# Running the norm chains of several token tiles in turns, as generators, in a two-layer encoder trunk

## The edit

The three helpers (statistics, norm ahead, norm behind with residual) get twins that are generators. `run_chains` keeps up to five of them active and steps each once per round, so the program order becomes an interleaving of the tiles: one projection chunk of each tile per round, then two squares of each tile per round, then the roots, then the reciprocals, and so on. It is used for the output projection with its two norms, for the norm at the end of a layer together with what follows it (the next layer's first norm, or the store of the output), and for the norms at the start of an item, where the second halo now comes last. Squares go through four scratch buffers, the root is written in place in PSUM, and the bank of the statistics is held from the first sum to the last scaling.

```diff
+        def g_rstd(src_fn, n):
+            b1 = yield from g_hold(1)
+            for c in range(8):
+                ap, keys = src_fn(c)
+                si = 14 + (sq_ctr[0] % 4)
+                sq_ctr[0] += 1
+                sq = scr(si, BF16, n)
+                ACT("activation", keys, scrk(si), out=sq, in_=ap, func=AF.Square)
+                PE("matmul", scrk(si) + KC, psk(b1), out=PSt[:, b1, 0:n], lhsT=onesm, rhs=sq,
+                   start=(c == 0), stop=(c == 7))
+                if c % 2 == 1:
+                    yield
+            ACT("activation", psk(b1) + KC, psk(b1), out=PSt[:, b1, 0:n], in_=PSt[:, b1, 0:n], func=AF.Sqrt,
+                bias=epsc, scale=1.0)
+            yield
+            DVE("reciprocal", psk(b1), psk(b1), out=PSt[:, b1, 0:n], in_=PSt[:, b1, 0:n])
+            yield
+            return b1
+
+        def g_prenorm(l, w, a, b, src_fn):
+            n = b - a
+            b2 = yield from g_rstd(src_fn, n)
+            for c in range(8):
+                ap, keys = src_fn(c)
+                DVE("scalar_tensor_tensor", keys + psk(b2) + KC, bk("H", [c], a, b),
+                    out=Ht[:, c, a:b], in0=ap, scalar=cpc(B_G + (l * 4 + w) * 8 + c), in1=PSt[:, b2, 0:n],
+                    op0=ALU.mult, op1=ALU.mult)
+                if c == 3:
+                    yield
+            release(b2)
+
+        def g_postnorm(l, w, a, b, Ybuf, yname):
...
+            b2 = yield from g_rstd(ysrc, n)
...
+            release(b2)
+
+        def run_chains(gens, max_active=5):
+            pending = list(gens)
+            active = []
+            while pending or active:
+                while pending and len(active) < max_active:
+                    active.append(pending.pop(0))
+                for g_ in list(active):
+                    try:
+                        next(g_)
+                    except StopIteration:
+                        active.remove(g_)
...
-            for (a, b) in c_tiles:
+            def g_wout_chain(a, b):
                 for op_ in range(2):
                     for c4 in range(4):
                         c = op_ * 4 + c4
                         bnk = fm_proj(wslots[op_], c4 * 1024, 8, lambda k, a=a, b=b: Mv[:, k, a - 128:b - 128], a, b,
                                       bk("M", range(8), a, b))
                         evac_copy(Yv[:, c, a - 128:b - 128], PSt[:, bnk, 0:b - a], psk(bnk), bk("Y", [c], a, b))
-                postnorm_residual(l, 1, a, b, Yv, "Y")
-                prenorm(l, 2, a, b, xsrc(a, b))
+                        yield
+                yield from g_postnorm(l, 1, a, b, Yv, "Y")
+                yield from g_prenorm(l, 2, a, b, xsrc(a, b))
+            run_chains([g_wout_chain(a, b) for (a, b) in c_tiles])
...
-            for ti, (a, b) in enumerate(c_tiles):
-                postnorm_residual(l, 3, a, b, Y2, "Y2")
+            def g_p9_chain(ti, a, b):
+                yield from g_postnorm(l, 3, a, b, Y2, "Y2")
                 if after_p9 is not None:
-                    after_p9(ti, a, b)
+                    yield from after_p9(ti, a, b)
+            run_chains([g_p9_chain(ti, a, b) for ti, (a, b) in enumerate(c_tiles)])
...
-                prenorm(0, 0, 0, 128, hsrc0)
-                prenorm(0, 0, 1408, 1536, hsrc1)
...
-                for (a, b) in tiles_of(128, 1408):
-                    prenorm(0, 0, a, b, xsrc(a, b))
+                run_chains([g_prenorm(0, 0, 0, 128, hsrc0)] +
+                           [g_prenorm(0, 0, a, b, xsrc(a, b)) for (a, b) in tiles_of(128, 1408)] +
+                           [g_prenorm(0, 0, 1408, 1536, hsrc1)])
...
-                layer(it, 0, 0, 1536, 128, 1408, gbase)
-                for (a, b) in tiles_of(128, 1408):
-                    prenorm(1, 0, a, b, xsrc(a, b))
+
+                def l2_pre(ti, a, b):
+                    yield from g_prenorm(1, 0, a, b, xsrc(a, b))
+                layer(it, 0, 0, 1536, 128, 1408, gbase, after_p9=l2_pre)
```

More of the change, by code:

```diff
@@ L393, in postnorm_residual, with g_hold @@
                         out=xs, in0=xs, in1=PSt[:, tms[cp_], 0:n], op=ALU.add)
+        def g_hold(nb):
+            bb = try_hold(nb)
+            while bb is None:
+                yield
+                bb = try_hold(nb)
+            return bb
+        sq_ctr = [0]
+        def g_rstd(src_fn, n):
[16 more added lines that the diff above has]
+            return b1
@@ new lines, in g_postnorm, with ysrc @@
+        def g_postnorm(l, w, a, b, Ybuf, yname):
+            n = b - a
+            def ysrc(c):
+                return Ybuf[:, c, a - 128:b - 128], bk(yname, [c], a, b)
+            b2 = yield from g_rstd(ysrc, n)
+            tms = {}
+            for c in range(9):
+                if c < 8:
+                    tb = nbank()
+                    while tb in [v for k_, v in tms.items() if k_ >= c - 1]:
+                        tb = nbank()
+                    tms[c] = tb
+                    DVE("scalar_tensor_tensor", bk(yname, [c], a, b) + psk(b2) + KC, psk(tb),
+                        out=PSt[:, tb, 0:n], in0=Ybuf[:, c, a - 128:b - 128], scalar=cpc(B_G + (l * 4 + w) * 8 + c),
+                        in1=PSt[:, b2, 0:n], op0=ALU.mult, op1=ALU.mult)
+                if c >= 1:
+                    cp_ = c - 1
+                    xs = Xt[:, cp_, a - 128:b - 128]
+                    DVE("tensor_tensor", psk(tms[cp_]) + bk("X", [cp_], a, b), bk("X", [cp_], a, b),
+                        out=xs, in0=xs, in1=PSt[:, tms[cp_], 0:n], op=ALU.add)
+            release(b2)
@@ L808, in store_tile @@
                           r=bk("X", range(8), a, b))
+                    return
+                    yield
                 layer(it, 1, 128, 1408, 256, 1280, gbase + NPIECE, after_p9=store_tile)
```

## The computation

```python
for l in range(DEPTH):                      # DEPTH = 2, D_MODEL = 1024
    h = rms_norm(x, norm_mix_pre[l])
    z = h @ w_in[l]
    branches = (short_conv, pool, spatial_gating, windowed_gqa)(z)
    merged = sum(sigmoid(h @ w_gate[l, i] + b_gate[l, i]) * (br @ w_branch[l, i]) for i, br in enumerate(branches))
    x = x + rms_norm(merged @ w_out[l], norm_mix_post[l])
    h = rms_norm(x, norm_ffn_pre[l])
    a, g = jnp.split(h @ w_ffn_in[l], 2, axis=-1)
    x = x + rms_norm((silu(a) * g) @ w_ffn_out[l], norm_ffn_post[l])
# rms_norm(x, gain): x * rsqrt(mean(x*x) + 1e-6) * gain
```

## Baseline

| | |
|---|---|
| Time, median of 2 runs | 10012.18 us (9801.65 to 10222.71) |
| Time of the profiled execution | 9806.89 us |
| Its span, slowest core (all cores) | 9805.1 us (9774.2 to 9805.1) |
| PE busy | 7738.7 us, 79% |
| DVE busy | 3819.1 us, 39% |
| ACT busy | 2856.3 us, 29% |
| Mean granted TensorE clock | 0.855 to 0.859 on the eight cores |
| Chain that ended last | PE 70%, DVE 15%, issue 7%, ACT 5%, DMA 2% |

### Profiler output for the unedited kernel

One profiled execution on the slowest core, in us unless ns is written; L12 is line 12 of the kernel. 1 busy time (PEld: TensorE's weight loads), 2 busy tenths in 40 slices (PEclk: granted clock), 3 DMA queues, 4 the chain that ended last, 5 costly groups with the idle time before them and its releaser, 6 DMA issues.

```text
span 9805.1 us, 115204 instructions; the slowest of 8 cores (9774.2 to 9805.1 us)
## 1 busy us (share of the span) xinstructions
PE 7738.7 (79%) x37464; PEld 3671.6 (37%) x38136; DVE 3819.1 (39%) x6997; ACT 2856.3 (29%) x5989; POOL 267.8 (3%) x511
## 2 busy tenths in 40 slices
PE   5887787789788678958958877867897886788688
PEld 2444333344333234523424443323453332344233
DVE  3334432533443444253253344334324334442532
ACT  3322321332232243133133223213312322431331
POOL 0000000000000000000000000000000000000000
PEclk9888888799888778968978888877998897789789
DMA  2222134022123312303422221341232233123033
GB/s 61 34 48 49 28 56 101 11 50 54 35 47 57 78 24 48 64 13 59 71 54 42 49 43 30 58 93 17 46 56 34 50 57 74 27 45 61 14 60 67
DMA packets 117556, 481.00 MB, mean 49 GB/s; under 512 B 8816, under 2 KB 27376, under 8 KB 92400
## 3 DMA queue, kind: packets, MB, share of 16 engines
q0 software_dynamic: 73008, 410.22, 24.1%
q1 hardware_dynamic: 43968, 63.38, 2.1%
HBM read 858.59 MB, written 25.17 MB: 90 GB/s over the span
## 4 chain that ended last, share of the span: by engine, by line
PE 70%; DVE 15%; issue 7%; ACT 5%; DMA 2%; DVEq 0%; another core or an unknown queue 0%; SPq 0%; ACTq 0%
PE PS L154 70%; DVE PS L154 8%; ACT SCR L154 4%; DVE H L154 2%; DVE SCR L154 2%; DMA SCR<-xin 1%; DVE SM L154 1%; DVE R L154 1%; DMA yout<-X 1%; DVE X L154 1%; ACT R L154 1%; DVEq L152 0%; ACT L154 0%; SPq L154 0%
## 5 line engine op out<-in xcount | busy, mean ns | idle before, releaser
L154 PE MATMUL PS<-H,WR 128*128 128x512 bf16 (+1 forms) x21509 | 4571.1, 366 | 241.8 <-DVE H L154 183.9
L154 PEld LDWEIGHTS PS<-H,WR 128*128 128x128 bf16 x21984 | 2173.6, 99 | 2434.4 <-issue 395.0
L154 PE MATMUL PS<-R,WR 128*128 128x512 bf16 (+1 forms) x8970 | 1967.3, 363 | 29.4 <-DVE H L154 19.3
L154 PE MATMUL PS<-SCR,CB 128*128 128x512 bf16 (+2 forms) x2257 | 919.6, 430 | 1287.4 <-ACT SCR L154 604.6
L154 PEld LDWEIGHTS PS<-R,WR 128*128 128x128 bf16 x9120 | 904.4, 99 | 929.4 <-issue 61.4
L154 DVE TENSOR_TENSOR SCR<-SCR,PS 128x512 bf16<-128x512 f32 (+1 forms) x960 | 609.2, 635 | 1553.1 <-ACT SCR L154 1437.5
L154 ACT ACTIVATE SCR<-PS 128x512 f32<-128x512 f32 (+3 forms) x906 | 525.4, 580 | 1932.3 <-PE PS L154 1773.3
L154 DVE TENSOR_TENSOR R<-SCR,PS 128x512 bf16<-128x512 f32 (+1 forms) x660 | 418.8, 634 | 1624.2 <-PE PS L154 1570.5
L154 ACT ACTIVATE SCR<-PS,CP 128x512 f32<-128x512 f32 (+1 forms) x960 | 618.5, 644 | 1325.4 <-PE PS L154 1272.3
L154 ACT ACTIVATE R<-PS 128x512 bf16<-128x512 f32 (+4 forms) x1062 | 480.2, 460 | 1689.2 <-PE PS L154 1652.0
L154 PEld LDWEIGHTS PS<-SCR,CB 128*128 128x128 bf16 x2304 | 230.4, 102 | 1842.2 <-issue 1741.1
(11 more groups left out here) (43 smaller groups left out, 2921.2 us busy)
## 6 DMA issues: line engine op xcount, KB each, us to landing
WR<-wst POOLq DMA_DIRECT2D x192, 1024.0 KB, 8.9
WR<-wst POOLq DMA_DIRECT2D x192, 640.0 KB, 6.6
WR<-wst POOLq DMA_DIRECT2D x96, 704.0 KB, 6.7
X<-xin SPq DMA_DIRECT2D x12, 2048.0 KB, 15.9
yout<-X SPq DMA_DIRECT2D x12, 2048.0 KB, 8.1
WR<-wst POOLq DMA_DIRECT2D x24, 512.0 KB, 5.2
X<-xin SPq DMA_DIRECT2D x6, 1024.0 KB, 14.9
SCR<-xin SPq DMA_DIRECT2D x12, 512.0 KB, 9.6
```

The costliest lines, as they stand in the source:

```text
L154: ins = getattr(h, name)(**kw)
```

## A guess before measuring

VectorE and latency were taken to set the pace in the norm stages, PE elsewhere. Stage losses of 62 us per item, 372 for six, gave about 10,180 us, trimmed to 10,150, between 9,960 and 10,280.

## Timing with the edit

Change in run time: +1.8%.

The changed kernel is slower by 1.8%: 1.0177 times the time before, 95% interval 1.0133 to 1.0221, so whether it is above or below 2% is not settled. Its executions took 9,974.66 us at the least (median of 11: 10,694.92), those of the kernel before 9,801.65 at the least (median of 10: 10,270.51).

What follows compares the result with a forecast made beforehand.

Steps and rivals of the forecast that it cites:

- the mechanism: Norm stages: chains run in lockstep, so projections bunch without norm work for DVE, then norms follow with nothing for PE.
- the price of the bunched squares: Projection of layer 0: 24 squares at 0.61 us and less, 13 us; squares of X behind the residual scaling, 9 us.
- the allowance for four buffers: Whole kernel: a little taken off the sum of about 10,180 us for four square buffers and fewer cold matmuls, giving 10,150.
- item start, with the last store: Item start: all five chains' squares precede DVE work and tiles finish together, +11 us; layer 1's last store about 3 later.
- projection, layer 0: Output projection with its norms, 2.5 tiles: bunched terms add to 118 us against 99, +19 per item.
- layer end, layer 0: End of layer 0: squares of all tiles come before the first reciprocal and again before the norm of X, +15 us.
- projection, layer 1: Output projection of layer 1 with two tiles: +14 us per item, by the terms used for layer 0.
- mixers: Outside the norm stages: PE is nearly full and nothing changes there.
- its two terms for squares: Projection of layer 0: 24 squares 13 us; squares of X 9 us, followed by the root, 1 us.
- by the same terms: Layer 1's projection, priced like layer 0's: bunched projections, squares, roots, reciprocals, residual scaling, X's squares, first tile's scaling; +14 us.
- The held bank: Projection of layer 0: a tile's first sum waits for its own last scaling, leaving 9 us of X's squares behind it.
- The strongest way to the other side: Projection stages: waits of 9.2 us (PE) and about 6 (DVE) paid once per stage; 15 us less each, about 9,620.

## Review

### Why the prediction had the direction and missed the size

The forecast was 10,150 us, 345 more than the 9,805 of the profiled execution before; measured were 1.8%, some 170 us more. The direction and the mechanism were right, the size was double. The forecast gave "slower by over 2%" a chance of 0.75; the measured interval, 1.3 to 2.2%, leaves that open.

**The main cause of the outcome is the interleaved order, and it costs 200 us.** Two kernels with the same helpers and the same choice of banks, one with the tiles' chains in lockstep and one with them one after another, took 9,896.9 and 9,696.5 us on core 1. The chains have the same steps, so stepping them in rounds puts all projections first and all norms behind them. Before, the reciprocal and the scaling of H of one tile (3.4 and 6.7 us) ran beside the next tile's projection (15.7 us); in lockstep PE has 192 projection matmuls in one piece, then waits. At the layer end, where there is nothing to project, lockstep puts the squares of all tiles ahead of the first reciprocal, and VectorE waits 16.3 us there instead of 5.1. By stage, item start costs 10.7 us more in lockstep, the projection of layer 0 14.4, the layer end 8.7, the projection of layer 1 1.4. In layer 1 lockstep also delays the first FFN matmul, by 10.5 us (83.7 us after the first projection matmul instead of 73.2), but the old order then waits 5.96 us for the second tile's H, which lockstep does not, and its first 32 FFN matmuls take 3.1 us longer. The item start also has the second halo in another place, which I did not separate.

**What gave part of it back.** The new helpers in the old order, with banks from the ring, took 9,696.5 us against 9,800.0 before: a gain of 103 us in one package of four square buffers, the root in place and one bank per statistic. The lowest free bank, as the change takes it, costs 62 us of that. The account on core 1: -103.5 helpers, +200.4 order, +62.0 lowest bank, together +158.9.

**The step that failed: the price of the bunched squares, and the allowance for four buffers.** The forecast priced the squares at 0.61 us each, from six that took 3.64 us through two buffers, and took about 30 us off the whole for the four buffers and some faster matmuls. Through four buffers 24 squares (16 of a full tile, 8 of a half one) took 10.85 us, where the forecast had 13; the tail of X's squares to the second reciprocals took 7.7 us, where it had 10 with the root. With two buffers put into the changed kernel and nothing else changed, core 1 took 10,166.9 us: the two more buffers were worth 208 us where about 30 were allowed. Per item, in us more than the kernel before:

| stage | forecast | changed kernel | changed, two buffers |
|---|---|---|---|
| item start, with the last store | 14 | 7.7 | 17.5 |
| projection, layer 0 | 19 | 12.5 | 20.9 |
| layer end, layer 0 | 15 | 7.0 | 16.4 |
| projection, layer 1 | 14 | 2.6 | 8.6 |
| mixers | 0 | -3.5 | -3.0 |
| sum | 62 | 26.3 | 60.4 |

So the sum of about 10,180 us came out for a kernel with two buffers. Part of that is luck. In the projection stage of layer 0 the forecast's terms add up to 118 us and the stretch with two buffers took 118.5, but its two terms for squares were 4.5 us too low even for two buffers (13 and 10 against 15.2 and 12.3) and the others together 4 us too high (the projections 36 against 34.5). The effect of deeper buffers had been counted once, as a small correction, though it acts on every bulk of squares: three tiles' squares stood ahead of a reciprocal twice in each of two stages. The Trainium skill, Perfetto Trace Analysis, section Optimization Strategy, says that the same gap repeating on the engine that should be saturated can mean too few buffers. The trace agrees: on ScalarE the gaps of 0.30 us, one per pair of squares, are gone with four.

**A second error, in layer 1.** The forecast gave the projection of layer 1 +14 us "by the same terms" and read no row of it before. It rose by 2.6 (93.2 to 95.8), and even with two buffers by 8.6. Up to the first FFN matmul it rose by 11.9 (75.7 to 87.6), near the forecast. But before, PE reached the FFN early there and then stood for tile 1's H:

```profile
1385.06 5.27 PE L154 MATMUL PS<-H,WR 128*128 128x512 bf16 x16
1396.38 9.86 PE L154 MATMUL PS<-H,WR 128*128 128x512 bf16 x32 [6.04 <-DVE H L154]
```

(PE in the kernel before, layer 1.) Those 6.0 us are lost in the kernel before and not in the lockstep one, where both tiles' H come almost together. Of the error of 11.4 us per item, 68 us in six, 2.1 had arisen up to the first FFN matmul; 6.0 are this wait, and 3.3 come from the first 32 FFN matmuls, which without the wait took 11.5 us before and 8.2 in the changed kernel.

**The held bank.** The forecast said that the held bank keeps a tile's first sum behind its own last scaling. That is right: with the bank from the common ring the changed kernel took 62 us less.

**The strongest way to the other side**, that first waits paid once per stage outweigh the bunching, did not come about: the lockstep order is slower in every stage. Paid once, the wait is no shorter, since all tiles' squares stand ahead of it. In the projection stage of layer 0 VectorE waited 12.0 us for the first reciprocals in lockstep, and 4.9, 3.6 and 2.2 us, together 10.7, tile by tile in the old order with the same helpers and banks. The forecast's figure for this case, 9,620 us, also is the time before less 12 times 15 us, and so sets the item starts and layer ends at no loss.

**My first test nearly misled me.** With the helpers in the old order and the bank used longest ago, the kernel was at 1.0173 times the time before, and the order seemed innocent. One row spoke against it: a projection matmul that reads no H had waited 11.09 us for the scaling of H. What the two share is the PSUM bank. Taking the bank from the ring removed the wait and 274 us (9,970.1 to 9,696.5). The Trainium skill, Perfetto Trace Analysis, section Matmuls, advises rotating independent matmul groups through the banks so that one group's evacuation overlaps the next group's matmuls. The trace agrees, and the 11.09 us show that a second allocator beside the ring can break the rotation.

Still open: how the 103 us of the helpers divide, what the place of the second halo does to the item start, how much of the 208 us of the buffers is the clock of TensorE, and whether chains started one projection apart gain anything. Tried with the colliding banks they took 9,998.0 us. The fastest kernel of all, with core 1 at 9,696.5 us, was the one with the new helpers, no interleaving and the banks from the ring.

### What to carry to other kernels

Chains of equal length stepped in rounds did not overlap different engines here; they lined the same stage up for all tiles, and what one tile's tail had hidden under the next tile's matmuls or squares was exposed. Before pricing a stretch from a row, look at how many buffers that row ran through, and whether the change alters that number. Where a sum comes out right, compare it term by term before trusting it. Where an instruction waits for an operand that it does not have, look for a shared bank, and take every bank from one allocator.

### What the hardware did that I had not expected

A square of a full tile takes 0.63 us alone, but 16 in a row through four buffers took 8.40 us (layer 1, core 1), 0.53 each:

```profile
1357.04 8.40 ACT L154 ACTIVATE SCR<-R 128x512 bf16<-128x512 f32 x16
```

Through two buffers they came every 0.61 to 0.62 us while PE's granted clock was 1.00, as in the kernel before, and every 0.73 us (pairs every 1.45) once it had fallen to 0.50, as in the changed kernel with two buffers. There the waits for a buffer and the lower clock came together, and no run separates them. So two more buffers of 1.5 KB per partition were worth 208 us in lockstep, clock included, more than the order costs. The FFN did not move: it took 276.8 and 220.8 us in all nine kernels, whatever stood ahead of it.
